# Another order of ScalarE's and VectorE's work within a block, and output steps one a block in two to four sets of buffers

**Trace summary.** The page is one execution under the profiler, slowest core; times in us unless marked ns, Lnnn a source line. Parts: engine busy times, 40 slices in busy tenths (PEclk is TensorE's granted clock), DMA queues, the critical chain, the costliest instruction groups (busy, mean ns, idle before and its releaser), DMA issues.

```text
span 4728.9 us, 67279 instructions; the slowest of 8 cores (4693.4 to 4728.9 us)
## 1 busy us (share of the span) xinstructions
PE 3842.3 (81%) x22818; PEld 1787.8 (38%) x22818; DVE 3064.2 (65%) x4184; ACT 801.7 (17%) x1308; POOL 406.7 (9%) x772
## 2 busy tenths in 40 slices
PE   0139999999999899888867777889998798888882
PEld 0124444444444444444333333334443343333330
DVE  1452222688889988867766666788887566564454
ACT  1101111222111111111121121111111132221110
POOL 1111111000000000000100000000000000000000
PEclk9869999999999999999988888999999899999996
DMA  9799998676678777777766776766665799989998
GB/s 192 153 162 183 182 183 173 139 157 147 151 167 172 160 147 167 130 147 151 147 137 141 140 149 131 148 126 132 134 132 118 186 210 217 223 204 230 225 218 284
DMA packets 310161, 791.47 MB, mean 167 GB/s; under 512 B 35776, under 2 KB 85056, under 8 KB 309824
## 3 DMA queue, kind: packets, MB, share of 16 engines
q0 software_dynamic: 110592, 402.70, 52.0%
q1 hardware_dynamic: 174464, 359.30, 25.4%
q10 hardware_dynamic: 24768, 25.17, 1.8%
HBM read 1022.73 MB, written 166.99 MB: 252 GB/s over the span
## 4 chain that ended last, share of the span: by engine, by line
PE 35%; DMA 28%; DVE 16%; issue 12%; another core or an unknown queue 2%; ACT 2%; SPq 1%; DVEq 1%; ACTq 0%; POOL 0%; POOLq 0%
PE psY L441 19%; PE psZ L441 9%; DMA yu<-v_d 6%; PE psX L441 5%; DMA yu<-w_ada 5%; DMA yu<-zr_d 4%; DMA aq<-w_ada 4%; DVE acc L843 2%; DMA pl_d<-aq 2%; DMA ops<-pl_d 2%; DMA outT<-yu 1%; DVE wq L1120 1%; PE psS L431 1%; DVE tt L1112 1%
## 5 line engine op out<-in xcount | busy, mean ns | idle before, releaser
L441 PE MATMUL psY<-ops,wq 128*128 128x512 bf16 x6912 | 1575.2, 385 | 125.5 <-ACT ob L696 48.4
L441 PEld LDWEIGHTS psY<-ops,wq 128*128 128x128 bf16 x6912 | 682.3, 99 | 977.9 <-issue 193.1
L441 PE MATMUL psY<-ops,tt 128*128 128x512 bf16 x2304 | 598.5, 419 | 269.7 <-ACT ob L662 269.7
L843 DVE SCALAR_TENSOR_TENSOR acc<-ub,c_wB,acc 128x512 f32<-128x512 f32 (+1 forms) x928 | 628.0, 746 | 0.2 <-issue 0.2
L441 PE MATMUL psZ<-ops,tt 128*128 128x512 bf16 x2304 | 529.1, 383 | 33.3 <-DVE ops L1279 24.3
L441 PE MATMUL psZ<-ops,wq 128*128 128x512 bf16 x2304 | 529.6, 384 | 30.1 <-DVE ops L1211 18.5
L441 PE MATMUL psX<-ops,wq 128*128 128x512 bf16 x2304 | 533.8, 386 | 0.0
L1317 POOL DMA_DIRECT2D wq<-w_in x448 | 237.4, 530 | 2763.8 <-PE psZ L441 1266.9
L441 PEld LDWEIGHTS psY<-ops,tt 128*128 128x128 bf16 x2304 | 238.4, 106 | 597.6 <-issue 387.9
L441 PEld LDWEIGHTS psZ<-ops,tt 128*128 128x128 bf16 x2304 | 226.8, 99 | 314.0 <-issue 49.3
L441 PEld LDWEIGHTS psZ<-ops,wq 128*128 128x128 bf16 x2304 | 227.1, 99 | 310.9 <-issue 46.6
(11 more groups left out here) (167 smaller groups left out, 2650.6 us busy)
## 6 DMA issues: line engine op xcount, KB each, us to landing
wq<-w_in POOLq DMA_DIRECT2D x448, 512.0 KB, 7.4
wq<-w_out POOLq DMA_DIRECT2D x128, 512.0 KB, 13.8
yu<-w_ada POOLq DMA_DIRECT2D x102, 512.0 KB, 18.9
aq<-w_ada POOLq DMA_DIRECT2D x90, 512.0 KB, 9.5
raw_d<-ob SPq DMA_DIRECT2D x32, 1024.0 KB, 13.4
yu<-xT SPq DMA_DIRECT2D x64, 512.0 KB, 6.7
yu<-raw_d SPq DMA_DIRECT2D x118, 256.0 KB, 7.5
ops<-pl_d ACTq DMA_DIRECT2D x12, 2048.0 KB, 21.4
```

The lines of the kernel that those rows point to most:

```text
L441: ins = e.matmul(out[:, 0:H], lhsT=weights[j], rhs=op(j, r), start=(start and j == 0), stop=(stop and j == KP - 1), skip_group_check=True)
L843: ins = e.scalar_tensor_tensor(out=out, in0=src, scalar=tap(k), in1=out, op0=ALU.mult, op1=ALU.add)
```

**Timings so far.**

| | before |
|---|---|
| time, median (lowest to highest of 3) | 4763.5 us (4742.18 to 5019.57) |
| profiled execution, its time / span of its slowest core | 4730.44 us / 4728.9 us |
| PE busy, share of the span | 3842.3 us, 81% |
| DVE busy | 3064.2 us, 65% |
| ACT busy | 801.7 us, 17% |
| POOL busy | 406.7 us, 9% |
| granted TensorE clock, mean of the slowest core | 0.924 |
| the chain that ended last | PE 35%, DMA 28%, DVE 16%, issue 12% |
| DMA | 791.47 MB, mean 167 GB/s |

**Reference program.**

```python
# B = 4, S = 4096, D = 4096, one layer; a_*, b_* have 2048 channels each
mod = silu(c) @ w_ada + b_ada                    # shift, scale, gate
h = rmsnorm(x, norm_g) * (1 + scale) + shift
a_b, a_c, a_x, a_z, b_v, b_g, b_z = split(h @ w_in)
y_a = a_b * causal_conv3(a_c * a_x) * silu(a_z)
u = causal_conv31(b_v * sigmoid(b_g)) + conv_b_b
y_b = silu(layernorm(u, ln_b_g, ln_b_b)) * silu(b_z)
x = x + gate * (concat(y_a, y_b) @ w_out)
out = rmsnorm(x, final_g)
```

**Patch.**

- Blocks are in another order: zz and bz alternate at the start of the first phase for the first 9 tiles of zz; the other 7 tiles of zz for p = 0 each stand right behind their cx block, so that their y_A is made directly from the two blocks' tiles, as for p = 1, without raw_d, co_d and a step. The product is written as bf16 into the block's own tile and stored from there.
- The other steps of y for p = 0 (18 of y_A, 32 of y_B) are one a block, in two sets of buffers; a step begins in block b, ends in b + 1 and is stored by SyncE in b + 2. The 32 steps of y_B for p = 1 are three a block in four sets, the second half's first. The final scaling of p = 0 has five buffers in place of three.
- ScalarE takes each block's first three evictions with little in between; a step's SiLU, the square of a finished convolution (now in place, 1024 wide, after its store) and the tanh and SiLU of the block before follow at other places. VectorE's operations are in another order likewise, and the taps of the convolution are spread over four places a block in place of three.

The diff, cut to its core:

```diff
+    fixed = []
     for k in range(CA // 2):
-        pairs0 += [block("cx", 0, 2 * k), block("cx", 0, 2 * k + 1)]
-        if k + 1 < CA // 2:
-            pairs0.append(block("bz", 0, k + 1))
-    mix0 = spread(0, [block("zz", 0, c) for c in range(CA)] + [block("bz", 0, 0)], pairs0, NWIN - CA - 1)
-    groups = []
-    for k in range(CA):
-        groups.append([block("cx", 1, k), block("zz", 1, k)])
-        if k < CA // 2 - 2:
-            groups.append([block("bz", 1, k)])
-    groups += [[block("bz", 1, CA // 2 - 2)], [block("bz", 1, CA // 2 - 1)]]
-    mix1, nv, c = [], NWIN - NWIN // 14, 0
-    for grp in groups:
-        while c < CA and c * nv // CA <= len(mix1):
-            mix1.append(block("vg", 1, c))
-            c += 1
-        mix1 += grp
-    assert len(mix1) == NWIN
+        fixed += [block("zz", 0, k), block("bz", 0, k)]
+    fixed.append(block("zz", 0, CA // 2))
+    groups0 = [[block("cx", 0, k)] + ([block("zz", 0, k)] if k >= RZ else []) for k in range(CA)]
+    groups1 = [[block("cx", 1, k), block("zz", 1, k)]
+               + ([block("bz", 1, k - 3)] if 3 <= k < 3 + CA // 2 else []) for k in range(CA)]
+    mix0 = fixed + mixed(0, groups0, NWIN - len(fixed), 0)
+    mix1 = mixed(1, groups1, NWIN - NWIN // 14 - 6, 4)
...
+    def direct(p, j):
+
+        return p == 1 or j >= RZ
...
+    S1 = phase_start[1] + NWIN // 7
     taps = {}
+    job_first, job_done = {}, {}
+    for half, (lo, hi) in enumerate(((S0, S1), (S1, 2 * NWIN))):
+        shut = ((phase_start[1] - 1, 3), (phase_start[1], 0), (2 * NWIN - 1, 3))
+        wins = [(b, k) for b in range(lo, hi) for k in range(4) if (b, k) not in shut]
+        for w, key in enumerate(wins):
+            taps[key] = []
+            for t in range(w * CA * NOPS // len(wins), (w + 1) * CA * NOPS // len(wins)):
+                n, k = half * CA + t // NOPS, t % NOPS
+                taps[key].append((n, k))
...
+    steps = []
+    for b in range(NWIN + 2, 2 * NWIN - 2):
+        ready = [t for t in todo if t[0] <= b]
+        if ready:
+            t = min(ready)
+            todo.remove(t)
+            steps.append(t[1:] + (b,))
...
+    lates = [(j, hf) for hf in (1, 0) for j in range(CA)]
+    NL = len(lates)
+    late_at = {}
+    for m in range(NL):
+        late_at[(LN[1] + 3 + m // 3, m % 3)] = m
...
+        ysl = [(yunit(4), yunit(5)), (yunit(6), yunit(7))]
+        hh_f = bass.AP(hh, 0, [[KC * (HALO + 2), 128], [1, 2 * H]]).bitcast(F32)
+        lsl = ysl + [(vs[:, 0:H], vs[:, H:T]), (sq[:], hh_f)]
+        zb = [yunit(0, 2), yunit(2, 2), yunit(6, 2), vs[:], aq[:].bitcast(F32)]
...
+            def silu_gate(n):
+
+                kind, j, hf, _ = steps[n]
+                z = ysl[n % 2][1]
                 w = 2 * j if kind == "ya" else 2 * CA + j
-                e.wait_ge(*loaded(n))
-                e.wait_ge(v_sb, small[at[("zz", 1, j) if kind == "ya" else shift_of_bz(j // 2)]] + 1)
-                e.activation(out=ysl[0][1], in_=ysl[0][1], func=AF.Silu, bias=shw[:, w:w + 1]).then_inc(a_sl, 1)
-
-            def silu_ln(b, pos):
-                n = step_a.get((b, pos))
-                if n is None or steps[n][0] != "yb":
-                    return
-                j, vt = steps[n][2], ysl[steps[n][6]][0]
-                e.wait_ge(v_ya, n + 1)
+                e.wait_ge(*step_loaded(n))
+                e.wait_ge(*(bias_ready("zz", j) if kind == "ya" else bias_ready("bz", j // 2)))
+                e.activation(out=z, in_=z, func=AF.Silu, bias=shw[:, w:w + 1]).then_inc(a_sl, 1)
...
+            def csquare(n):
+
+                e.wait_ge(v_sh, n + 1)
+                e.wait_ge(d_v, 16 * (n + 1))
+                e.activation(out=conv_out(n), in_=conv_out(n), func=AF.Square).then_inc(a_csq, 1)
...
-                if b in job_done:
-                    n = job_done[b]
-                    e.wait_ge(v_conv, n + 1)
-                    if n > 0:
-                        e.wait_ge(v_stat, n)
-                    if n == CA:
-                        e.wait_ge(p_one, ONE_LN[0] + 4)
-                    csquare(n, 0)
                 for pp in range(2):
                     if b == LN[pp]:
                         e.wait_ge(v_stat, CA * (pp + 1))
                         e.activation(out=sq[:], in_=psV[0][:], func=AF.Copy).then_inc(a_vq, 1)
                 if b == phase_start[3] + 1:
-                    e.wait_ge(v_zs, 4 * NOUT)
+                    e.wait_ge(v_zs, 2 * NOUT)
+                    e.wait_ge(v_y, NY + NL)
                     e.activation(out=sq[:], in_=psV[0][:], func=AF.Copy).then_inc(a_zc, 1)
-                silus(b, 0)
...
+                if b > 0:
+                    late_silu(b - 1)
...
-                silu_ln(b, 0)
-                silus(b, 1)
+                if b - 1 in step_at:
+                    n = step_at[b - 1]
+                    if steps[n][0] == "yb":
+                        silu_ln(steps[n][1], ysl[n % 2][0], n + 1)
+                late_ln(b, 0)
+                late_ln(b, 1)
+                hsquare(b, 0)
+                if b in halo_store:
+                    n = small[b]
+                    e.wait_ge(v_smb, halo_store[b])
+                    e.activation(out=smb[n % 2][:, 1, 0:HALO], in_=smb[n % 2][:, 1, 0:HALO], func=AF.Tanh,
+                                 scale=0.5).then_inc(a_smt, 1)
+                if b - 1 in n_z:
+                    zsquare(b - 1, 0)
+                if b in done_job:
+                    csquare(done_job[b])
+                if b in step_at:
+                    silu_gate(step_at[b])
...
+            def y_begin(n):
+
+                kind, j, hf, _ = steps[n]
+                x, z = ysl[n % 2]
+                e.wait_ge(*step_loaded(n))
+                if kind == "ya":
+                    e.wait_ge(a_sl, n + 1)
+                    e.wait_ge(*bias_ready("zz", j))
+                    e.scalar_tensor_tensor(out=x, in0=x, scalar=shw[:, 2 * j + 1:2 * j + 2], in1=z, op0=ALU.add,
+                                           op1=ALU.mult).then_inc(v_ya, 1)
+                else:
+                    norm(x, hf, 0)
+
+            def y_end(n):
+
+                x, z = ysl[n % 2]
+                if steps[n][0] == "ya":
+                    e.wait_ge(v_ya, n + 1)
+                    e.wait_ge(*co_loaded(n))
+                else:
+                    e.wait_ge(a_ls, n_yb[n])
+                    e.wait_ge(a_sl, n + 1)
+                e.tensor_tensor(out=y_out(n), in0=x, in1=z, op=ALU.mult).then_inc(v_y, 1)
...
-                ysteps(b, 0)
-                hfinish(b, 0)
-                lnsteps(b, 0)
-                fins(b, 0)
+                if b == HF + 2:
+                    e.wait_ge(a_ln, 1)
+                    e.reciprocal(out=hs, in_=hs).then_inc(v_hf, 1)
+                lnsteps(b)
+                if b == phase_start[3] + 2:
+                    e.wait_ge(a_rz, 1)
+                    step(e.reciprocal(out=rz, in_=rz))
+                late_begin(b, 0)
+                late_begin(b, 1)
+                conv_taps(b, 1)
+                if b > 0 and blocks[b - 1][0] not in ("cx", "out"):
+                    post(b - 1)
...
-                ysteps(b, 3)
-                hsteps(b, 3)
-                hfinish(b, 3)
...
+                if b - 1 in step_at:
+                    y_end(step_at[b - 1])
+                if b in step_at:
+                    y_begin(step_at[b])
+                late_end(b, 2)
+                hsteps(b, 1)
+                if b - 1 in n_z:
+                    zsum(b - 1, 1)
+                for t in fin.get(b, ()):
+                    final(t)
+                conv_taps(b, 3)
...
             def load_step(n):
-                kind, p, j, hf, _, _, buf = steps[n]
+                kind, j, hf, _ = steps[n]
+                x, z = ysl[n % 2]
                 cols = slice(hf * H, (hf + 1) * H)
-                if n == 0:
+                if n < 2:
                     e.wait_ge(d_hst[0], 16 * (KC // 2))
-                elif n < NYM:
-                    e.wait_ge(v_y, n)
-                elif n < NYM + 3:
-                    e.wait_ge(v_y, NYM)
-                    e.wait_ge(*step_stored(NYM - 1))
-                    e.wait_ge(d_zy, 16 * CA)
-                    e.wait_ge(p_one, ONE_LN[1] + 3)
+                    e.wait_ge(d_hst[1], 16 * (KC // 2))
                 else:
-                    e.wait_ge(v_y, n - 2)
+                    e.wait_ge(*step_stored(n - 2))
+                sem_l = step_loaded(n)[0]
                 if kind == "ya":
-                    stored(at[("zz", p, j)])
-                    stored(at[("cx", p, j)])
-                    e.dma_start(out=ysl[0][1], in_=raw_d[p * NZ + j][:, 0, cols]).then_inc(d_yl[0], 16)
-                    e.dma_start(out=ysl[0][0], in_=raw_d[p * NZ + j][:, 1, cols]).then_inc(d_yl[0], 16)
-                    if n > 0:
-                        e.wait_ge(*step_stored(n - 1))
-                    e.dma_start(out=yunit(6), in_=co_d[j][:, cols]).then_inc(d_yl[0], 16)
```

(111 more changed lines are left out.)

589 lines of the change are left out of this document (296 added, 293 removed).

**Predicted.** The prediction took TensorE to set the blocks' pace, idle in the second window phase through ScalarE's waits for loads. From 4745 us it took 190 there and 25 in the output phases: 4530 us, range 4430 to 4650.

**Effect.** The kernel now needs 9.3% less time.

| | before | after |
|---|---|---|
| time, median (lowest to highest) | 4760.91 us (4742.18 to 5019.57) | 4315.92 us (4296.31 to 4330.73) |
| ratio, 95% interval | | 0.9075 [0.9021, 0.9128] |
| profiled span, slowest core | 4728.9 us | 4329.2 us |
| PE / DVE / ACT busy | 3842.3 / 3064.2 / 801.7 us | 3746.0 / 3051.7 / 793.5 us |
| DMA | 791.47 MB | 769.40 MB |

The change takes 9.25% off the kernel's time; the predicted 4530 us and its range, which ended at 4430 us, lie above the measured time. In several experiments part of the executions had the cores of one die at a lower clock, which lengthens the median (half of them in e_all, e_single and a_order, whose profiled time therefore stands beside it), and the ratios are formed without these executions.

A forecast was written before the change was run, and what follows sets the result against it.

The forecast's parts named there:

- Two sets of buffers and almost a block of lead free the loads: Second window phase: loads get two sets and almost a block of lead; part of the 190 us counted there.
- third part: Second window phase: a step's SiLU is put behind three evictions; part of the 190 us, not sized alone.
- The rate of the quiet stretch: Second window phase, 1900 to 3100 us: 34.8 blocks at 27.6 us for 34.5, 240 us less, 190 kept.
- The first phase gains nothing: First phase keeps its pace, VectorE busy 700 of 800 us with seven more direct tiles to make; 0 us.
- The output phases give 25 us: Output phases: loads wait less with four sets; 50.6 us lost to the eviction, 25 counted as DMA is 0.90 busy.
- The clock falls with the waits and comes back: Second window phase: granted clock falls with TensorE's waits, 0.89 from 1900 to 3100 us against 0.95 from 3100 to 3500.
- The other side: Loads wait behind stores in SyncE, hold ytmp; fuller first phase falls behind VectorE; about 4780 us; slower by over 2%: 0.03.

The follow-up runs named there:

- e_all: Kernel before with 14 y_A steps left out (tiles filled by copy), zz product and halo's tanh moved; 4592.65 us, profiled 4515.51, ratio 0.9506.
- e_single: Kernel before, 14 and three more y_A steps left out (copies instead), zz product, halo's tanh and third tap lump moved; 4495.13 us, profiled 4414.18.
- a_order: Changed kernel with four places of order undone: blocks' own tanh and SiLU, halo's tanh, convolution square, zz product; 4434.26 us, profiled 4376.73.

**Why the prediction was wrong in size and partly in cause.**

The direction and the stage were right: the second w_in phase (the 56 blocks for the second half of the tokens) gave 312.5 of the 411.5 us between the profiled executions (medians of the cores: 1803.0 to 1490.5 us, and 4717.6 to 4306.1 us in all). The main cause is the number of steps of y in a block. With two steps in a block on one set of buffers, the second load starts only when the first step's product is done, 17.7 us after the load before it, and ScalarE waits for it ahead of evictions that TensorE needs. The kernel before had 22 such blocks: they took 37.5 us on average, a block with one step 28.0. Taking 14 y_A steps out of it, which leaves four such blocks, shortened the phase from 1803.0 to 1659.5 us and the kernel to a ratio of 0.9677; on top of the other edits, taking out three more, which leaves none, gave another 38 us. That is 181.5 of the 312.5 us, from runs that left out steps and filled their tiles by a copy. The rest is the order of VectorE's work, 101.5 us in two places, and 29.5 us that stay open.

TensorE's wait for a block's first eviction in the second phase shows the same: 229.9 us in the kernel before, 111.1 with 14 steps left out, 76.9 with the zz product (VectorE's product of a zz block's tile with the cx block's result) and the halo's tanh moved as well, 37.7 with one lump of convolution taps moved too, and 4.3 with no block of two steps (each on the slowest core of its profile).

Step by step:

- *Two sets of buffers and almost a block of lead free the loads.* This was the wrong cause. With the changed kernel put back on one set, the load issued only after the product of the step before, the second phase took 1495.0 us beside 1490.5 and the ratio was 0.9085 beside 0.9075. ScalarE's own waits for loads rose from 163 to 258 us, and TensorE lost nothing that can be measured. One step a block fits through one set; the fall from two steps to one matters. The prediction named the 14 dropped steps too, but only as one of three parts, and it did not see that they take 18 of the 22 blocks with two steps away. Its third part, the steps' SiLU behind three evictions, was misread: the first step of a block had its SiLU at that place already, and only the second had it ahead of the block's last eviction. Two sets with two steps in a block were not tested. With one set and no block of two steps in the kernel before, ScalarE waited 37.7 us for these loads in the phase, and TensorE hardly at all.
- *The rate of the quiet stretch from 3100 to 3500 us, 27.6 us a block, is what the stage can reach; it is applied to the 1200 us from 1900 to 3100 us alone, and 50 of the 240 us are kept back: 190 us.* This is the term that was mis-sized, and the main reason why the measured time lay outside the range. The phase went to 1499.3/56 = 26.8 us a block. At that mean rate the 34.8 blocks of the 1200 us gave 269 us, for 190 counted, and the other 21, at 28.6 us a block before, another 39, for none counted. The quiet stretch was itself slowed: behind each direct zz block (a zz block whose y_A is made at once) the first eviction waited for a VectorE product placed behind convolution taps (56.9 us over 12 times in the phase before), so that three blocks took 82.0 us there where three took 72.5 after. Moving that product alone gave 32 us, and with the steps thinned 49.5. The 50 us kept back were for the gate's weights and late landings. TensorE's wait for these weights did grow to 48.3 us, from 27.5, but the stage reached the lower rate with that wait in it.
- *The first phase gains nothing, as VectorE is busy 700 of 800 us there.* This term failed too: the phase gained 60.5 us (core medians 1856.5 to 1796.0), while VectorE's busy time there rose from 993.4 to 1032.5 us. That busy time did not bound the phase, places did: with the halo's tanh behind the third eviction, not ahead of it, the phase took 22 us less, and with the third lump of taps behind the block's last add another 13.5 us less. Ahead of the third eviction the tanh had waited for VectorE for 70.4 us over 10 times, and TensorE for that eviction for 37.3 us. The remaining 25 us were not isolated.
- *A lump of taps was not looked at.* In the second phase the same move, one line, was worth 52 us: the add behind which the SiLU of a block's own tiles stands came earlier, and ScalarE's wait for it fell from 107.3 to 43.7 us. The opposite test agrees only in part: putting the SiLU itself back to the block's end in the changed kernel cost nothing (ratio 0.9073). There the add already comes ahead of the last taps, and the SiLU waited for it for 9.7 us.
- *The output phases give 25 us, as the first eviction holds TensorE less there with four sets.* The number came near by luck. The two phases gave 34.5 and 3.5 us, but TensorE's wait for the first eviction rose from 39.8 to 78.7 us in them. In the first output phase that wait stayed (14.3 and 14.9 us), TensorE's whole idle time fell from 50.8 to 27.5 us and its busy time from 406.0 to 394.4. No run isolates the cause. The runs that kept the old output phases stayed at 458 to 463 us in the first one, those that kept the new ones at 414 to 435 us; the 3.5 us of the last phase are within the spread, as runs with its old code took 585 to 594.5 us for 599.5.
- *The clock falls with the waits and comes back.* Right: 0.91 to 0.98 in the second phase, and the same matmuls took 1441.6 us for 1508.0. The stalls themselves were 242 of the 308.5 us between the slowest cores. A slot of sixteen matmuls takes 3.45 us at the full clock here, and behind a 7.45 us stall 13 matmuls took 5.70 us, 438 ns each, at a granted clock of 0.50. By the Trainium skill, page "TensorE: Matmul & The Clock Gate", section "Part 1: The HAM clock gate", back-to-back matmuls of 512 columns start 215.7 ns apart at 2.4 GHz and 426.7 ns at 1.2 GHz; the first agrees with 3.45 us for 16, and the 438 ns are close to the second.
- *The other side: SyncE's order makes loads late and ytmp is held.* It did not happen: TensorE's wait for ytmp in the second phase went from 23.7 to 0.9 us.

The sum for the second phase, each a measured step, one on top of the other from the kernel before: fewer steps 143.5, the zz product 49.5, the taps 52, the last two-step blocks 38, together 283; the last 29.5 us down to the changed kernel's 1490.5 us stay open (direct tiles in place of left-out steps, other places, another order of blocks). Part of the 143.5 us may come from the DMA traffic of the steps left out; no run kept that traffic without the steps.

**What to carry to other kernels.**

Count what a block must pass through a single buffer before buying a second one. Here a chain of load, compute and release took 17.7 us and a block some 25: it lengthened the blocks that held it twice and cost nothing that could be measured in blocks that held it once. A wait of an engine is harmful only where something that TensorE needs comes too late by it, so read who waits for the waiting engine. The same SiLU waited 466 us for loads in the second phase of the kernel before, in 22 blocks twice, the second time ahead of the last eviction, and TensorE with it; in the changed kernel put back on one set of buffers, never twice in a block, it waited 258 us harmlessly. And a calm stretch of a trace is no ceiling: look for its own periodic wait before using its rate.

**What the runs showed that was not expected.**

Waits overlap, so single edits do not add up: the zz product was worth 32 us alone, 49.5 with the steps thinned, and undoing it together with three other places in the changed kernel cost only 24.5 us in the second phase. VectorE can be 86% busy over a whole phase (1293.6 of 1499.3 us) with TensorE at 96% (1441.6 us); here it mattered where its lumps stand, not its busy share.
